# Keys' stage in another order on four engines

### What is the reference?

```python
z = rms_norm(h, attn_norm_g) @ w_in
u_pool, c_q, c_kv, k_rope = split(z)
y_pool = multiscale_pool(u_pool, w_pool, pool_scale)     # windows of 2, 4, 8, 16 rows
q  = rms_norm(c_q, q_a_norm_g) @ w_q_b                   # 8 heads x 96
kv = rms_norm(c_kv, kv_a_norm_g) @ w_kv_b                # 8 heads x (64 keys + 64 values)
k_nope = rms_norm(k_nope, k_norm_g[:64]); k_rope = apply_rope(rms_norm(k_rope, k_norm_g[64:]))
y_mla = causal_attention(q, k, v)                        # softmax in float32
h = h + concat(y_pool, y_mla) @ w_out
g = rms_norm(h, ffn_norm_g)
h = h + (silu(g @ w_gate) * (g @ w_up)) @ w_down
```

### What was edited?

Nothing is added to or taken from the computation. Only the order in the lists of TensorE, VectorE, ScalarE and GpSimd differs, with one wait added: ScalarE's `values(4)` waits until the pooled input weights have been used, since its place in memory overlaps their operand `x0`.

```diff
--- before.py
+++ after.py
@@ -685,10 +685,10 @@
                 pool.memset(vv[:, NT].bitcast(F32), 0.0).then_inc(v_padded, 1)
 
             key_rope(0)
+            query_heads()
             key_rope(1)
-            query_heads()
+            gain_weights()
             key_rope(2)
-            gain_weights()
             key_rope(3)
             key_rope(4)
             split_lo(T_POOL + 1)
@@ -696,10 +696,10 @@
             key_rope(6)
             windows(0)
             key_rope(7)
-            split_lo(T_MIX)
             windows(1)
             key_rope(8)
             windows(2)
+            split_lo(T_MIX)
             windows(3)
             pad_last_values()
             for n in ON_POOL[2:]:
@@ -865,6 +865,9 @@
                 a.wait_ge(v_done, t + 1)
                 if t == 0:
                     a.wait_ge(fac_ready, 1)
+                if t == V_EARLY:
+
+                    a.wait_ge(w_used, T_POOL + 2)
                 if t == NT:
 
                     a.wait_ge(v_padded, 1)
@@ -905,45 +908,48 @@
 
             key_squares(0)
             values(0)
-            query_roots()
             key_root(0)
             key_squares(1)
+            query_roots()
+            split_hi(T_POOL, block=0)
             values(1)
-            key_root(1)
-            split_hi(T_POOL, block=0)
             key_squares(2)
             split_hi(T_POOL, block=1)
+            key_root(1)
             kT_high(0)
             key_root(2)
-            values(2)
             split_hi(T_POOL, block=2)
             key_squares(3)
+            values(2)
+            values(3)
+            key_root(3)
+            kT_high(1)
+            key_squares(4)
             split_hi(T_POOL, block=3)
-            kT_high(1)
-            key_root(3)
-            values(3)
-            key_squares(4)
-            split_hi(T_POOL + 1, half=0)
+            split_hi(T_POOL + 1)
             kT_high(2)
             key_root(4)
-            split_hi(T_POOL + 1, half=1)
             qT_high(0)
             key_squares(5)
             kT_high(3)
+            key_squares(6)
             key_root(5)
             qT_high(1)
-            for t in range(6, NT + 1):
-                key_squares(t)
-                kT_high(t - 2)
-                key_root(t)
-                if t == 6:
-                    split_hi(T_MIX)
-            kT_high(NT - 1)
+            kT_high(4)
+            key_root(6)
+            kT_high(5)
+            key_squares(7)
+            split_hi(T_MIX)
+            key_root(7)
+            kT_high(6)
+            key_squares(8)
+            kT_high(7)
+            key_root(8)
             values(4)
+            values(5)
             pooled_high()
-            values(5)
-            kT_high(NT)
             values(6)
+            kT_high(8)
             values(7)
 
             a.activation(r2[:, :], ss[:, 0:1], ACT.Exp, scale=0.0)
@@ -1289,24 +1295,28 @@
                 d.tensor_tensor(p_lo[:, :, :], p_raw[:, :, :], p_hi[:, :, :].bitcast(F32), ALU.subtract)\
                     .then_inc(p_lo_ready, 1)
 
+            def query_inverses():
+                d.wait_ge(root_ready, 2)
+                d.reciprocal(fac[:, QN0:N_FAC], fac[:, QN0:N_FAC]).then_inc(fac_ready, 1)
+
             key_sums(0)
-            d.wait_ge(root_ready, 2)
-            d.reciprocal(fac[:, QN0:N_FAC], fac[:, QN0:N_FAC]).then_inc(fac_ready, 1)
             key_norm(0)
+            key_sums(1)
+            query_inverses()
             values_low(0)
-            key_sums(1)
-            key_norm(1)
-            values_low(1)
             split_pool_lo(0)
             key_sums(2)
-            split_pool_lo(1)
+            values_low(1)
+            key_norm(1)
             kT_low(0)
             key_norm(2)
+            key_sums(3)
             values_low(2)
-            key_sums(3)
+            split_pool_lo(1)
+            values_low(3)
             kT_low(1)
             key_norm(3)
-            values_low(3)
+            split_pool_lo(2)
             key_sums(4)
             kT_low(2)
             key_norm(4)
@@ -1315,20 +1325,26 @@
             kT_low(3)
             key_norm(5)
             qT_low(1)
-            split_pool_lo(2)
             split_pool_lo(3)
-            for t in range(6, NT + 1):
-                key_sums(t)
-                kT_low(t - 2)
-                key_norm(t)
-                pool_input(t - 6)
-            kT_low(NT - 1)
-            pool_input(POOL_GROUPS - 1)
+            kT_low(4)
+            pool_input(0)
+            key_sums(6)
+            key_norm(6)
+            kT_low(5)
+            key_sums(7)
+            pool_input(1)
+            key_norm(7)
+            kT_low(6)
+            key_sums(8)
+            pool_input(2)
+            key_norm(8)
+            pool_input(3)
+            kT_low(7)
             values_low(4)
             values_low(5)
             pooled_low()
-            kT_low(NT)
             values_low(6)
+            kT_low(8)
             values_low(7)
             mixed()
 
@@ -1678,24 +1694,29 @@
             values(1)
             keys(2)
             key_turn(0)
+            keys(3)
             values(2)
-            keys(3)
+            values(3)
             key_turn(1)
-            values(3)
+            keys(4)
             query_turn(0)
-            keys(4)
+            keys(5)
             key_turn(2)
-            keys(5)
+            values(4)
+            keys(6)
             key_turn(3)
+            keys(7)
             query_turn(1)
             norm_row()
-            for t in range(6, NT + 1):
-                keys(t)
-                key_turn(t - 2)
-                pool_in(t - 6)
-            key_turn(NT - 1)
-            pool_in(POOL_GROUPS - 1)
-            values(4)
+            key_turn(4)
+            pool_in(0)
+            key_turn(5)
+            pool_in(1)
+            keys(8)
+            key_turn(6)
+            pool_in(2)
+            key_turn(7)
+            pool_in(3)
             values(5)
             key_turn(NT)
             values(6)
```

### What does the profiler show before the change?

One profiled execution on the slowest core, in us unless ns is written; L12 is line 12 of the kernel. 1 busy time (PEld: TensorE's weight loads), 2 busy tenths in 40 slices (PEclk: granted clock), 3 DMA queues, 4 the chain that ended last, 5 costly groups with the idle time before them and its releaser, 6 DMA issues.

```text
span 246.1 us, 3558 instructions; the slowest of 8 cores (244.2 to 246.1 us)
## 1 busy us (share of the span) xinstructions
PE 228.4 (93%) x1305; PEld 197.1 (80%) x1305; DVE 196.8 (80%) x294; ACT 169.5 (69%) x235; POOL 62.9 (26%) x63
## 2 busy tenths in 40 slices
PE   6299999999777989999999999899999999999994
PEld 6299999898556878779997868688888888888983
DVE  1548997689979875879997689699988969969782
ACT  2467979867885443489998498789929749577540
POOL 1000033029939386003567473000000000000000
PEclk9769999999999999999999999999999999999999
DMA  5999999818100005469607779999999999999602
GB/s 96 297 323 338 301 324 309 290 51 298 45 0 0 4 1 157 186 189 258 238 0 254 257 202 292 329 342 334 337 332 336 341 341 344 342 324 342 249 0 85
DMA packets 10001, 55.93 MB, mean 227 GB/s; under 512 B 1360, under 2 KB 1616, under 8 KB 4608
## 3 DMA queue, kind: packets, MB, share of 16 engines
q1 hardware_dynamic: 9952, 55.67, 69.3%
q0 software_dynamic: 32, 0.03, 0.1%
HBM read 55.18 MB, written 0.52 MB: 226 GB/s over the span
## 4 chain that ended last, share of the span: by engine, by line
PE 73%; DVE 12%; ACT 5%; DMA 3%; POOL 3%; issue 3%; SPq 0%; ACTq 0%
PE ps L1456 20%; PE ps L1458 19%; PE ps L1457 19%; DMA x_raw<-in_x 3%; DVE w_lo L1080 3%; PE ps L1733 3%; PE ps L1743 3%; DVE w_lo L1066 1%; PE ps L1714 1%; DVE kT_lo L1252 1%; POOL win L669 1%; PE ps L1711 1%; PE ps L1715 1%; ACT w_hi L746 1%; PE ps L1606 1%
## 5 line engine op out<-in xcount | busy, mean ns | idle before, releaser
L1080 DVE TENSOR_TENSOR w_lo<-w_raw,w_hi 128x2048 fp32r<-128x2048 f32 x32 | 73.1, 2327 | 6.9 <-ACT w_hi L746 6.9
L746 ACT ACTIVATE w_hi<-w_raw 128x2048 fp32r<-128x2048 f32 (+2 forms) x44 | 72.5, 1685 | 2.5 <-DMA w_raw<-in_w 2.5
L1456 PE MATMUL ps<-w_hi,gT_hi 128*128 128x512 f32 (+1 forms) x96 | 36.6, 381 | 1.4 <-DVE w_lo L1080 0.8
L679 POOL TENSOR_TENSOR w_lo<-w_raw,w_hi 128x2048 fp32r<-128x2048 f32 (+1 forms) x7 | 29.9, 4270 | 30.3 <-ACT w_hi L746 30.3
L1458 PE MATMUL ps<-w_hi,gT_lo 128*128 128x512 f32 (+1 forms) x96 | 35.9, 374 | 0.0
L1457 PE MATMUL ps<-w_lo,gT_hi 128*128 128x512 f32 (+1 forms) x96 | 35.8, 373 | 0.0
L1456 PEld LDWEIGHTS ps<-w_hi,gT_hi 128*128 128x128 f32 x96 | 18.1, 188 | 5.1 <-DVE w_lo L1080 1.3
L1458 PEld LDWEIGHTS ps<-w_hi,gT_lo 128*128 128x128 f32 x96 | 18.1, 188 | 3.4
L1457 PEld LDWEIGHTS ps<-w_lo,gT_hi 128*128 128x128 f32 x96 | 18.1, 189 | 3.1
L1456 PE MATMUL ps<-w_kv_hi,x_hi 128*128 128x288 f32 (+1 forms) x64 | 19.2, 300 | 0.0
L1457 PE MATMUL ps<-w_kv_lo,x_hi 128*128 128x288 f32 (+1 forms) x64 | 18.9, 295 | 0.0
(11 more groups left out here) (215 smaller groups left out, 558.8 us busy)
## 6 DMA issues: line engine op xcount, KB each, us to landing
w_raw<-in_w SPq DMA_DIRECT2D x39, 1024.0 KB, 14.9
x_rows<-in_x_rows SPq DMA_DIRECT2D x7, 512.0 KB, 8.4
w_raw<-in_w SPq DMA_DIRECT2D x3, 768.0 KB, 17.8
x_raw<-in_x SPq DMA_DIRECT2D x2, 1024.0 KB, 14.9
w_kv_raw<-in_w_kv SPq DMA_DIRECT2D x2, 576.0 KB, 8.4
x_raw<-in_x SPq DMA_DIRECT2D x1, 1104.0 KB, 22.2
x_raw<-in_x SPq DMA_DIRECT2D x1, 576.0 KB, 8.5
x_raw<-in_x SPq DMA_DIRECT2D x1, 512.0 KB, 12.0
```

The source lines that it names most:

```text
L679: pool.tensor_tensor(w_lo[s][:, 0:w], w_raw[s][:, 0:w], w_hi[hi_slot(n)][:, 0:w].bitcast(F32), ALU.subtract).then_inc(w_lo_on_pool, 1)
L746: last = a.activation(w_hi[hi_slot(n)][:, c], w_raw[s][:, c], ACT.Copy, scale=gain)
L1080: last = d.tensor_tensor(w_lo[s][:, 0:w], w_raw[s][:, 0:w], w_h[:, 0:w].bitcast(F32), ALU.subtract)
L1456: pe.matmul(out, l_h, r_h, start=first, stop=False)
```

### What were the times without the change?

| what | before |
|---|---|
| median of 3 runs | 249.11 us (248.59 to 249.59) |
| the profiled execution, its own time | 248.16 us |
| its span | 246.1 us |
| TensorE busy | 228.4 us (93%) |
| VectorE busy | 196.8 us (80%) |
| ScalarE busy | 169.5 us (69%) |
| GpSimd busy | 62.9 us (26%) |
| chain of waits: TensorE / VectorE / ScalarE / GpSimd | 73% / 12% / 5% / 3% |

### What was expected?

TensorE, nearly full in the keys' stage, was taken to stay the limit in heads and network. Most of its 2.4 us lead is lost; the pooling chain's 0.9 us remains: 249.1 - 0.9 = 248.2 us, range 246.4 to 249.6.

### Faster or slower?

Change in run time: -1.2%.

The change made the kernel faster. Over 4 runs each the new order took 246.15 us (245.85 to 246.65), and the ratio to the kernel before was 0.9884, with a 95% interval of 0.9849 to 0.9919: 1.2%, or about 2.9 us of 249.1 us. One run of the kernel before, at 269.7 us, was in a slower state and is left out.

A forecast was written before the change was run, and what follows sets the result against it.

The forecast's parts named there:

- TensorE's waits for the low half of turned keys, forecast to shrink: Keys' stage: products between turns shrink the second turn's wait from 1.55 to about 0.5 us; the fourth's goes.
- The product of values 4 done early, and lost again because TensorE stands before values 5: Keys' stage end: values 4 had filled the hole from 93.69 to 95.14; now TensorE stands still in it.
- TensorE about 2.4 us ahead at the last pooled input: When the last pooled input is made, TensorE leads by about 2.4 us, nearly all values 4 done early; mostly lost afterwards.
- The pooling's own chain starts and ends about 0.9 us earlier: Pooling: values 5 starts near 94.2 instead of 95.14, and that 0.9 us reaches heads and network.
- the landing of the first block of pooled weights: ScalarE comes to this block earlier, but it lands only at 59.69: first high half 1.3 us later than 61.41.
- The way to slower, a late first high half of turned keys that nothing wins back: Keys' stage: first high half 1.3 us late, VectorE has hardly a gap, so all moves by 1.3 us, to 250.4.

### Why was the prediction right in part?

The forecast was 248.2 us, a gain of 0.9 us, with the largest chance, 0.44, on a change within 0.5%; measured were 246.15 us, a gain of 1.2% or 2.9 us. That is 0.25 us below the lower end of the range of 246.4 to 249.6; the direction was right, the size too small by two thirds.

**The main cause of what was measured.** The four pooled groups pass through one bank one after another, over TensorE, VectorE and GpSimd. The last of them frees the bank for values 5, and from there to the first score the time is fixed: 6.53 us before, 6.33 us after. The change brought the last pooled input forward by 2.26 us on the median core (42.39 to 40.13 us after the first product of keys), the first score by 2.46 us, and everything behind it by as much (144.7 us in both kernels). Taken as a sum, the 2.46 us have four parts: 0.66 us from the low half of the third block of pooled weights, moved ahead on VectorE; 0.48 us from the low half of the mixers' weights, moved back on GpSimd (each was measured by putting it back alone); 0.20 us from the shorter way from the last pooled input to the first score, whose cause was not tried; and the rest, 1.1 us, from the new order of keys and turns. It needs the lists of all four engines: with TensorE's list alone the ratio was 0.9983, with the other three alone 1.0072, with all 0.9884. Part of what the halves lacked was clock: on 3 of 8 cores with TensorE's list alone and on 2 with the other three alone, TensorE ran about 3.3 us of this stage at half its clock, on 1 before and on none after. How much of the 2.9 us on the slowest core this makes, beside the 2.46 us of the median core, was not tried.

**TensorE's waits for the low half of turned keys, forecast to shrink: right, but not what was gained.** The wait before the second turn was to fall from 1.55 to 0.5 us and that before the fourth to go: on the slowest core the first fell to 0.39 us, and the other went. A wait before the third turn, 0.51 us on the slowest core and 1.30 us on core 4, was not foreseen. On core 4 all of them fell from 3.7 to 1.8 us. With TensorE's list alone they fell even to 1.2 us, and the last pooled input came only 0.5 us earlier there, for most of the time went into a wait of 1.2 us before values 5 and 0.4 us more for a pooled input.

**The product of values 4 done early, and lost again because TensorE stands before values 5: right.** The new wait is 1.21 us. With the product of values 4 put back behind the last `pool_in`, the wait vanished and that for turned keys rose by 0.8 us; the ratio was 0.9890, the same as with it early.

**TensorE about 2.4 us ahead at the last pooled input: right in kind, too small.** On core 4 the last `pool_in` ended 2.1 us earlier after the first product of keys (41.3 to 39.2 us), with the 1.4 us of values 4 done besides: 3.5 us. The standstill took 1.2 us of it, where the prediction had it take 1.5 of 2.4 us. The prediction called nearly all of its 2.4 us the product of values 4, but that product is 1.45 us; the other 0.9 us was its earlier pooling.

**"The pooling's own chain starts and ends about 0.9 us earlier": here the prediction failed.** That this chain carries the gain was right, the term was far too small: the first pooled input was done 1.77 us and the last 2.26 us earlier on the median core. Two things were mis-sized.

- Its start. I set 1.3 us against the gain, for the landing of the first block of pooled weights, read from the slowest core alone. In the profile of the kernel before no other core waited for it at all. After the change ScalarE waited 2.70 us for it on core 1, 1.7 on core 6, 1.4 on core 5, 0.5 on core 3. The waits of 1.4 and 1.7 us show no cost: cores 5 and 6 had the first pooled input at 29.01 and 29.10 us, the median being 29.12. Core 1 was later, at 29.86 us, but core 3 was as late (29.83 us) with a wait of 0.5 us; the norms that start VectorE's part were ready there 0.5 us later than on core 4, but whether that is the cause was not tried. On core 1 itself the first score came 1.8 us earlier, on the median core 2.5.
- Its way. GpSimd's low half of the mixers' weights, 1.28 us, stood before the second windows; the prediction left it out of the sum. With it alone put back in the new kernel, the last pooled input came 0.48 us later. The low half of the third block of pooled weights, moved into an earlier gap of VectorE, had no term of its own either: put back, it cost 0.66 us and brought 0.62 us of a wait back that was 1.1 us before.

These two parts together are 1.1 us of the 2.5. The rest of the 1.77 us at the first pooled input (1.77 - 0.66 = 1.1 us) is left to the new order of keys and turns on all engines at once and was not split further: TensorE's list alone brought the first pooled input forward by 0.47 us on the median core, the other three lists alone made it 0.14 us later there, and about 0.2 us earlier on the three cores that had no wait for weights and no low clock (30.66 to 30.71 against 30.89 us).

**The way to slower, a late first high half of turned keys that nothing wins back: did not happen.** On core 1 it was 1.6 us later (10.51 after 8.90 us from the first product of keys), and that core's stage was still 1.8 us shorter (48.99 to 47.20 us).

The Trainium skill, on the page Perfetto Trace Analysis, in the section Tensor Engine Instruction (MATMUL, LD_WEIGHTS), calls the execution queues of ScalarE, VectorE and GpSimd strictly first in, first out. A run agrees for ScalarE: with TensorE's old list and the three new ones it stood 2.09 us at the square of keys 6, while the queries' second high half, next but one in its list, had its input ready.

### What carries over to other kernels?

When engines with fixed lists pass work round through a bank of which there is only one, follow that chain from its first link to its last, and put every item of every engine's list against it; here waits taken away elsewhere mostly came back in another place (2.5 us less for turned keys brought 0.5 us). Change the lists together, since half of a new order can be worth nothing (0.9983) or cost (1.0072) where the whole wins 1.2%. Read a landing time on all cores before it goes into the sum: the slowest core's can be one that no other core has. Read the granted clock of every core in the stage as well, before a median is trusted.

### What did the runs show that was not expected?

With all four lists new, a wait for weights of up to about 2 us at the head of this stage cost nothing: with values 4 put back, core 3 waited 2.1 us and had its first score at 46.31 us, the median being 46.30. That does not carry over to the other orders: with TensorE's old list and the other three new, core 3 waited 2.0 us, and its first pooled input came at 32.18 us, where cores 0, 2 and 6, without a wait, had 30.7.

TensorE's granted clock fell to half for about 3.3 us in the middle of this stage on some cores of the kernel before and of both half changes, on 6 of 24, and on none of the 32 cores with all four lists new. Ahead of the fall TensorE had stood, 0.62 us on one such core and 2.26 us on another; but the new order has standstills too, up to 1.30 us on core 4, so what keeps the clock up there stays open.

The share of time that the waits view gives to "issue" can be a plain wait: TensorE's 1.21 us ended 0.10 us after the VectorE instruction that it depends on, in every kernel where values 5 had nothing in front of it.
